# Four of sixteen expert pairs scattered to memory rows and gathered back, in a hybrid encoder on one Trainium2 core

## The chip, the cores and the metric

The kernel is one program on one core of a Trainium2 chip. Its time is the device time of one execution, in microseconds (us). TensorE is called PE here, VectorE DVE, ScalarE ACT, GpSimd POOL and SyncE SP; SP issues nearly all transfers of weights, POOL the gathers by a list of indices. All arithmetic is in 32-bit floats.

## The reference

Two layers over 512 tokens (two requests of 256) of width 1024. Each layer mixes tokens (two attentions, gated and projected back) and then runs a mixture of experts:

```python
h = rms_norm(x, ln_ffn)
g_logits = h @ w_gr + b_gr                      # 4 groups, the best one is taken
e_logits = (h @ w_er + b_er)                    # 32 experts, 8 in a group
top_v, top_i = top_k(e_in_group, 2)             # two experts inside the group
gate = softmax(g_logits)[group] * softmax(top_v)
for each token and each of its two experts e:
    out[token] += gate * ((silu(h @ w_gate[e]) * (h @ w_up[e])) @ w_down[e])
x = x + out
```

Here w_gate and w_up are 1024 x 256 for each expert, w_down 256 x 1024. The expert weights of a layer, 100.7 MB, are read once.

## The kernel before

The mixing half fills PE with products of split weights. It ends with eight chunks j of gated output (chunk weights are loaded two ahead into the ring, 12288 columns of 32-bit words in each of the 128 partitions) and with the output product by four parts of w_out. Then comes the routing: ACT writes the normed rows of each block of 128 tokens to `token_rows` in DRAM; DVE picks group and experts and ranks the tokens of each expert; PE and DVE turn the ranks into `idx`, for each slot of each pair of experts the token that sits there.

The expert stage handles 16 pairs r = 0..15, an iteration each; two pairs form one of 8 groups i. An expert has 64 slots, so a pair fills the 128 partitions, and slots without a token stay zero. For each pair:

- POOL clears a buffer of `xrows` and gathers the pair's token rows into it (L667, L669). There are four buffers.
- PE transposes the rows, 4 + 4 blocks (`row_transposes`, L1554), one pair ahead; DVE and ACT scale them on the way out of PSUM.
- PE multiplies by gate and up weights (`gate_up`, 32 products), ACT and DVE make the hidden rows (L878, L1241), PE transposes these (`hidden_transposes`, L1605) and multiplies by the down weights (`down`, 16 products).
- ACT (L889) and DVE (L1259) write the weighted result as a high and a low part into `y_parts`. DVE marks in `chosen` (L1249), one-hot, to which token each slot belongs.
- `combine` adds a group's results to their tokens: 8 units (4 token blocks x 2 halves of the width), each four products of 128 x 128 one-hots with 128 x 512 results, spread over the two iterations that follow the group; DVE adds each unit to x (L1207).

The weights of a pair are two loads of 2 MB (`load_gate_up`) and two of 1 MB (`load_down`). There is room for two pairs: slots 0 and 1 in the ring for even pairs, 2 and 3 in the arena for odd ones. SP loads the next pair's gate/up weights into a slot when the products from it are done, and the down weights likewise (L493, L498). SP takes its waits and loads strictly in the order of its code, and its transfers go through one queue. Before the stage, pair 0 and half of pair 1 are loaded as places come free, slots 2 and 3 after the last output product (`out_ps`), and the down weights of pair 1 only when the second gather has landed (L526).

The arena places overlap with those of the mixing half: slots 2 and 3 share columns with parts of the attention data and of w_out. Which load can start when follows from this. All kernel lines are of one hand-written order; semaphores with counted values tie the engines together. All products go through `mm` at L1275.

## Time and profile before

| | us |
|---|---|
| median of three runs | 1280.94 |
| lowest and highest run | 1276.05 and 1282.36 |
| profiled execution, first to last instruction | 1275.9 |

The profiled execution has no time of its own beside its span; what lies around the span is therefore read from the runs: the lowest is 0.15 us above it, the median 5.0 us.

How to read the rows below: a line of the timeline has the start, the duration, the engine, the kernel line, the operation with what it writes and reads, the count, and in brackets the idle time before it with what ended that. A row of the table by stretches has the busy time of each engine and the number of instructions, then PE's granted clock as a share of full speed, the busy share of the DMA engines and what they moved. An answer on transfers gives for each kind the issues, the size and the median time from the issue to the landing; where the row counts one issue, it is that one's own time.

### The profile page before, as it was taken

What the parts mean: (1) busy time and instruction counts of PE and PEld (TensorE: products, weight loads), DVE (VectorE), ACT (ScalarE), POOL (GpSimd) and SP (SyncE); (2) the same over time, 40 slices, a digit from 0 to 9 for tenths busy, and PEclk for the clock granted to TensorE, in tenths of its full rate; (3) what the DMA queues carried; (4) which work ended last, traced back from release to release, by engine and by line L of the source; (5) the groups of instructions that cost most, each with busy time, mean ns of one, the idle gap of its engine ahead of it and who ended that gap; (6) DMA issues with size and microseconds to landing.
All of it is one profiled execution on the core that took longest, in us unless ns stands there. A gap on an engine that the chain in (4) does not pass through costs nothing.

```text
span 1275.9 us, 16238 instructions
## 1 busy us (share of the span) xinstructions
PE 1227.7 (96%) x5914; PEld 820.4 (64%) x5914; DVE 553.9 (43%) x922; ACT 418.1 (33%) x878; POOL 259.0 (20%) x304
## 2 busy tenths in 40 slices
PE   5999999999988999999999999999999999999996
PEld 5976777888873444444588677688888644444443
DVE  3446444442462333433464554534443423443335
ACT  3426752221232222222252477322222322222222
POOL 4464630000002111100323656100010111111000
PEclk9999999999999999999999999999999899999998
DMA  9501015323447999999912100423351699999991
GB/s 304 185 2 50 1 50 162 90 82 131 163 197 295 420 420 420 419 420 422 361 28 99 51 1 1 142 80 93 99 231 67 226 413 419 419 419 420 420 403 73
DMA packets 110299, 277.43 MB, mean 217 GB/s; under 512 B 12272, under 2 KB 74224, under 8 KB 102032
## 3 DMA queue, kind: packets, MB, share of 16 engines
q1 hardware_dynamic: 102528, 257.96, 53.0%
q0 software_dynamic: 6400, 13.74, 3.2%
q10 hardware_dynamic: 1296, 4.72, 0.9%
q8 instruction: 48, 0.79, 0.3%
q14 instruction: 27, 0.22, 0.1%
HBM read 278.47 MB, written 8.40 MB: 225 GB/s over the span
## 4 chain that ended last, share of the span: by engine, by line
PE 86%; DMA 5%; DVE 3%; ACT 2%; issue 1%; DVEq 1%; POOL 1%; ACTq 1%; POOLq 0%; SPq 0%
PE bank L1275 80%; PE bank L1554 2%; DMA ring<-w_gate_up 2%; PE bank L1422 2%; DMA token_rows<-arena 1%; DMA ring<-w_in 1%; DMA arena<-token_rows,idx 1%; PE bank L1484 1%; DVE small L1068 1%; PE bank L1605 1%; ACTq L826 1%; DVE w_chunk_low L937 1%; ACT arena L819 0%; DVE arena L1064 0%; ACT w_chunk_high L688 0%
## 5 line engine op out<-in xcount | busy, mean ns | idle before, releaser
L1275 PE MATMUL bank<-arena 128*64 128x512 f32 (+4 forms) x1314 | 277.9, 512 | 4.7 <-ACT arena L784 2.4
L1275 PEld LDWEIGHTS bank<-arena 128*64 128x64 f32 (+2 forms) x1314 | 123.1, 148 | 137.6 <-issue 118.0
L1275 PE MATMUL bank<-ring,arena 128*64 128x512 f32 (+1 forms) x800 | 187.2, 599 | 1.5 <-DMA ring<-w_gate_up 0.8
L1275 PEld LDWEIGHTS bank<-ring,arena 128*64 128x64 f32 (+1 forms) x800 | 60.1, 140 | 114.2 <-issue 112.3
L1275 PE MATMUL bank<-y_parts,chosen 128*128 128x512 f32 x512 | 132.7, 403 | 0.0
L1207 DVE TENSOR_TENSOR x<-x,bank 128x512 f32<-128x512 f32 x128 | 87.8, 688 | 41.0 <-PE bank L1275 39.6
L1275 PEld LDWEIGHTS bank<-y_parts,chosen 128*128 128x128 f32 x512 | 91.9, 189 | 20.4 <-issue 3.3
L1275 PE MATMUL bank<-hT_gate_low,w_chunk_high 128*128 128x512 f32 x256 | 101.7, 397 | 1.5 <-issue 1.2
L1275 PE MATMUL bank<-hT_gate_high,w_chunk_low 128*128 128x512 f32 x256 | 101.2, 395 | 0.0
L1275 PE MATMUL bank<-hT_gate_high,w_chunk_high 128*128 128x512 f32 x256 | 101.2, 395 | 0.0
L1241 DVE TENSOR_TENSOR arena<-arena,bank 128x256 f32<-128x256 f32 x32 | 13.5, 421 | 192.4 <-ACT arena L878 192.4
L937 DVE TENSOR_TENSOR w_chunk_low<-ring,w_chunk_high 128x3072 fp32r<-128x3072 f32 x14 | 47.0, 3358 | 84.8 <-ACT w_chunk_high L688 84.8
L1259 DVE SCALAR_TENSOR_TENSOR y_parts<-bank,small,y_parts 128x512 fp32r<-128x512 f32 x64 | 48.1, 751 | 75.9 <-ACT y_parts L889 75.9
L889 ACT ACTIVATE y_parts<-bank,small 128x512 fp32r<-128x512 f32 x64 | 44.0, 687 | 111.4 <-PE bank L1275 111.4
L630 POOL TENSOR_TENSOR arena<-arena,small 128x1024 f32<-128x1024 f32 x32 | 62.7, 1958 | 76.3 <-DVE small L1053 75.9
L878 ACT ACTIVATE arena<-bank 128x256 f32<-128x256 f32 x32 | 12.3, 384 | 198.2 <-PE bank L1275 198.2
L667 POOL MEMSET arena<- 128x1024 f32 x24 | 22.9, 953 | 252.5 <-PE bank L1554 252.5
L688 ACT ACTIVATE w_chunk_high<-ring 128x3072 fp32r<-128x3072 f32 x14 | 38.8, 2770 | 88.6 <-DMA ring<-w_in 88.6
L1275 PEld LDWEIGHTS bank<-hT_gate_low,w_chunk_high 128*128 128x128 f32 x256 | 48.0, 188 | 14.3 <-issue 1.6
L648 POOL CAST tri_ones<-cst 128x256 fp32r<-128x256 f32 x2 | 0.8, 397 | 271.9 <-PE bank L1275 271.9
L1275 PEld LDWEIGHTS bank<-hT_gate_high,w_chunk_high 128*128 128x128 f32 x256 | 48.0, 188 | 11.7
L1275 PEld LDWEIGHTS bank<-hT_gate_high,w_chunk_low 128*128 128x128 f32 x256 | 48.0, 188 | 11.3
(222 smaller groups left out, 2067.8 us busy)
## 6 DMA issues: line engine op xcount, KB each, us to landing
ring<-w_gate_up SPq DMA_DIRECT2D x32, 2048.0 KB, 18.0
arena<-w_gate_up SPq DMA_DIRECT2D x32, 2048.0 KB, 18.1
ring<-w_down SPq DMA_DIRECT2D x32, 1024.0 KB, 17.0
arena<-w_down SPq DMA_DIRECT2D x32, 1024.0 KB, 17.7
ring<-w_in SPq DMA_DIRECT2D x34, 512.0 KB, 6.5
arena<-w_out SPq DMA_DIRECT2D x8, 1024.0 KB, 6.2
ring<-w_in SPq DMA_DIRECT2D x4, 1024.0 KB, 13.3
ring<-w_oa SPq DMA_DIRECT2D x16, 256.0 KB, 2.9
```

What stands on the lines that cost most here:

```text
L630: pool.tensor_tensor(p_, p_, rowinv[:, n % 2, :].unsqueeze(2).broadcast_to([P, C, S]), ALU.mult).then_inc(prob_ready, 1)
L667: pool.memset(xrows[:, r % 4, :], 0.0)
L688: act.activation(part.flat_high, part.flat, ACT.Copy).then_inc(w_high, 1)
L826: act.drain().then_inc(exp_done, 1)
L889: act.activation(y_parts[r // 2 % 2][:, 0, n, half * 512:(half + 1) * 512], bank[4 + half][:, :], ACT.Copy, scale=w_slot[:, r:r + 1]).then ...
L937: dve.tensor_tensor(part.flat_low, part.flat, part.flat_high, ALU.subtract).then_inc(w_low, 1)
L1207: dve.tensor_tensor(part, part, bank[LAST_BANKS[n % 4] if i == GROUPS - 1 else 6 + n % 2][:, :], ALU.add).then_inc(combine_done, 1)
L1241: dve.tensor_tensor(hid[:, n, :], silu[:, n, :], bank[2][:, F:2 * F], ALU.mult).then_inc(hid_done, 1)
L1259: dve.scalar_tensor_tensor(out=y[:, 1, n, cols], in0=bank[4 + half][:, :], scalar=w_slot[:, r:r + 1], in1=y[:, 0, n, cols], op0=ALU.mult, ...
L1275: return pe.matmul(out, lhsT, rhs, start=first, stop=last)
L1422: m = pe.transpose(bank[4 + b][:, (k * 2 + i) * P:(k * 2 + i + 1) * P], soft[:, m_ % 2, 2 * b + i, k * P:(k + 1) * P], ident)
L1554: m = pe.transpose(bank[u][:, k * P:(k + 1) * P], xrows[:, r % 4, at:at + P], ident)
```

## The change

Pairs 0 to 3 (NS = 4, groups 0 and 1; together the eight experts of the first group of the router) no longer go through `chosen`, `y_parts` and `combine`. ACT writes their weighted results whole into `sent` (two buffers where `chosen` lies), POOL scatters these rows to a DRAM array `choice_rows` of 2 x 512 rows, one half for a token's first and one for its second choice (`send`). A slot without a token, and in the way back a choice that belongs to another pair or pass, has an index beyond the bounds and moves nothing. In the iterations after NS, POOL gathers for each of the four blocks of tokens the two choices back into two cleared buffers (`fetch_back`), and DVE adds them to x. Four small products of `flag_parts` tell which choice a slot holds, and DVE makes the two lists of indices. `choice_rows` is filled once, in layer 0, with rows of the inputs by four transfers on SP's queue.

The arena is laid out anew: slots 2 and 3 lie first, `xrows` behind them, and only two of its four buffers serve the pairs' rows; the others take the rows that come back. The places of `y_parts`, unused at first, hold a third set of gate/up weights (`extra`), that of pair 2. Gate/up of pair 4 follows pair 0's products, that of pair 3 pair 1's, and from pair 5 on the order is as before. w_down is stored so that a partition's part is one row of 8 KB (two of 4 KB before), and the loads that run beside the routing are cut into rows of 4 KB (`ROUTING_ROW`). In the diff the indentation is shortened and the no-operations behind waits are left out.

```diff
+slots23, slots23_at = take(2 * SLOT)
 xrows_, _ = take(4 * D)
-slots23, slots23_at = take(2 * SLOT)
...
+out3_high_at = slots23_at + SLOT
+merged_at = out3_high_at + 4 * T
...
-merged = split_rows("merged_high", cT_at), split_rows("merged_low", qk_at)
+merged = split_rows("merged_high", merged_at), split_rows("merged_low", qk_at)
...
+back = xrows[:, 2:4, :]
+extra = [arena[:, at:at + 4096] for at in (soft_at, hT_at)]
+sent = arena[:, chosen_at:chosen_at + 4 * T].rearrange("p (b d) -> p b d", b=2)
...
+ROUTING_ROW = 4096
+GATE_UP_AFTER = {0: 4, 1: 3}
...
+            if j == 1 and l == 0:
+                for k in range(2):
+                    for b, y in enumerate((x_prompt, x_sample)):
+                        sp.dma_start(choice_rows[k * T + b * S:k * T + (b + 1) * S, :], y[0, :, :]).then_inc(choice_filled, 16)
...
+        def load_gate_up(e, b, row_bytes=None):
+            dst = slot[b][:, 0:4096] if b < 4 else extra[b - 4]
             src = w_gate_up[bass.ds(l, 1), bass.ds(e, 1)].rearrange("a b p n -> (a b p) n")
-            sp.dma_start(slot[s][:, 0:4096], src).then_inc(gate_up_in[s], 16)
-            src = w_down[bass.ds(l, 1), bass.ds(e, 1)].rearrange("a b (k p) d -> p (a b k) d", p=P)
-            sp.dma_start(slot[s][:, 4096:6144].rearrange("p (k d) -> p k d", k=FC), src).then_inc(down_in[s], 16)
+            sp.dma_start(dst, src, max_dma_last_dim=row_bytes).then_inc(gate_up_in[b], 16)
+        def load_down(e, b, row_bytes=None):
+            src = w_down[bass.ds(l, 1), bass.ds(e, 1)].rearrange("a b p n -> (a b p) n")
+            sp.dma_start(slot[b][:, 4096:6144], src, max_dma_last_dim=row_bytes).then_inc(down_in[b], 16)
+        def gate_up_of(r, row_bytes=None):
+            for e in range(2):
+                load_gate_up(2 * r + e, 4 + e if r == 2 else 2 * (r % 2) + e, row_bytes)
+        def down_of(r, row_bytes=None):
+            for e in range(2):
+                load_down(2 * r + e, 2 * (r % 2) + e, row_bytes)
...
         load_gate_up(1, 1)
+        load_gate_up(2, 2)
+        load_down(2, 2)
...
         sp.wait_ge(out_ps, l * 8 + 8)
-        for i in (2, 3):
-            load_gate_up(i, i)
+        load_gate_up(3, 3, ROUTING_ROW)
+        load_down(3, 3, ROUTING_ROW)
+        sp.wait_ge(router_ps, l * C + C)
+        load_gate_up(5, 5, ROUTING_ROW)
+        sp.wait_ge(rows_out, (l + 1) * (16 * C))
+        load_gate_up(4, 4, ROUTING_ROW)
         sp.wait_ge(passes_ready, l + 1)
         n_pass = sp.value_load(passes[0:1, 0:1], min_val=1, max_val=MAX_PASS)
...
-        sp.wait_ge(rows_in[1], sp.snap(groups_before) * 8 + 16)
-        for i in (2, 3):
-            load_down(i, i)
+            for r in range(PAIRS):
+                nxt = GATE_UP_AFTER.get(r, r + 2)
+                if r != 2 and nxt < PAIRS:
+                    sp.wait_ge(gate_up_ps, seen * (2 * PAIRS) + (2 * r + 4))
+                    gate_up_of(nxt)
+                if r + 2 < PAIRS:
+                    sp.wait_ge(y_ps, seen * (4 * PAIRS) + (4 * r + 8))
+                    down_of(r + 2)
...
+            def gather(r):
+                if r >= 2:
+                    pool.wait_ge(xs_ps, seen * (2 * PAIRS) + (2 * r - 2))
+                    pool.memset(xrows[:, r % 2, :], 0.0)
+                    pool.drain()
+                pool.indirect_dma_start(out=xrows[:, r % 2, :], out_offset=None, in_=token_rows,
+                                        in_offset=bass.IndirectOffsetOnAxis(ap=idx[:, r:r + 1], axis=0),
+                                        bounds_check=T - 1, oob_is_err=False).then_inc(rows_in[r % 2], 16)
+            def send(r):
+                if r == 0:
+                    pool.wait_ge(choice_filled, 16 * 4)
+                    pool.wait_ge(w_slot_ready, seen + 1)
+                pool.wait_ge(y_high, seen * (2 * PAIRS) + (2 * r + 2))
+                pool.indirect_dma_start(out=choice_rows, out_offset=bass.IndirectOffsetOnAxis(ap=idx_send[:, r:r + 1], axis=0),
+                                        in_=sent[:, r % 2, :], in_offset=None,
+                                        bounds_check=2 * T - 1, oob_is_err=False).then_inc(rows_sent[r % 2], 16)
+            def fetch_back(c):
+                if c == 0:
+                    for b in range(2):
+                        pool.wait_ge(rows_sent[b], seen * (8 * NS) + 8 * NS)
+                    pool.wait_ge(back_ready, seen + 1)
+                else:
+                    pool.wait_ge(back_done, seen * C + c)
+                    for k in range(2):
+                        pool.memset(back[:, k, :], 0.0)
+                    pool.drain()
+                for k in range(2):
+                    pool.indirect_dma_start(out=back[:, k, :], out_offset=None, in_=choice_rows,
+                                            in_offset=bass.IndirectOffsetOnAxis(ap=idx_back[:, k, c:c + 1], axis=0),
+                                            bounds_check=2 * T - 1, oob_is_err=False).then_inc(back_in[k], 16)
+            for r in range(3):
+                gather(r)
             for r in range(PAIRS):
-                if r >= 4:
-                    pool.wait_ge(xs_ps, seen * (2 * PAIRS) + (2 * r - 6))
-                    pool.memset(xrows[:, r % 4, :], 0.0)
-                    pool.drain()
-                pool.indirect_dma_start(out=xrows[:, r % 4, :], out_offset=None, in_=token_rows,
-                                        in_offset=bass.IndirectOffsetOnAxis(ap=idx[:, r:r + 1], axis=0),
-                                        bounds_check=T - 1, oob_is_err=False).then_inc(rows_in[r % 4], 16)
-            for b in range(4):
-                pool.wait_ge(xs_ps, seen * (2 * PAIRS) + (2 * (PAIRS - 4 + b) + 2))
+                if r + 3 < PAIRS:
+                    gather(r + 3)
+                if r < NS:
+                    send(r)
+                if NS <= r < NS + C:
+                    fetch_back(r - NS)
+            pool.wait_ge(back_done, seen * C + C)
+            for k in range(2):
+                pool.memset(back[:, k, :], 0.0)
+            for b in range(2):
+                pool.wait_ge(xs_ps, seen * (2 * PAIRS) + (2 * (PAIRS - 2 + b) + 2))
...
+                if 2 <= r < NS:
+                    act.wait_ge(rows_sent[n], seen * (8 * NS) + 16 * (r // 2))
                 for half in range(2):
                     act.wait_ge(y_ps, seen * (4 * PAIRS) + (4 * r + 2 * half + 6))
+                    if r < NS:
+                        act.activation(sent[:, n, half * 512:(half + 1) * 512], bank[4 + half][:, :], ACT.Copy,
+                                       scale=w_slot[:, r:r + 1]).then_inc(y_high, 1)
+                        continue
                     act.activation(y_parts[r // 2 % 2][:, 0, n, half * 512:(half + 1) * 512], bank[4 + half][:, :], ACT.Copy,
...
+            dve.tensor_scalar(flag_parts, one_pair[:, 0, :, 0:NS], -float(T), None, ALU.mult)
...
-                if i >= 1:
+                if i - 1 >= G0:
                     add_combined(seen, i - 1, range(4 * n, 4 * n + 4))
+                if r == 1:
+                    step(dve.tensor_tensor(slot_rank, key[:, :, :, 0], key[:, :, :, 1], ALU.min))
+                    dve.tensor_scalar(not_here, slot_rank, float(BLK), float(2 * T), ALU.is_ge, ALU.mult)
+                    step(dve.tensor_scalar(slot_rank, slot_rank, 0.0, float(2 * T), ALU.is_lt, ALU.mult))
+                    dve.tensor_tensor(not_here, not_here, slot_rank, ALU.add)
+                    step(dve.tensor_reduce(elsewhere, pen[:, :, 0:SENT], AX.X, ALU.max))
+                    step(dve.tensor_scalar(elsewhere, elsewhere, 0.0, float(2 * T), ALU.is_lt, ALU.mult))
+                    step(dve.tensor_tensor(elsewhere, elsewhere, token, ALU.add))
+                    step(dve.tensor_tensor(not_here, not_here, elsewhere.unsqueeze(1).broadcast_to([P, 2, C]), ALU.add))
+                    for k in range(2):
+                        dve.tensor_scalar(idx_back[:, k, :], not_here[:, k, :], float((k + 1) * T), None, ALU.add)
+                    dve.drain().then_inc(back_ready, 1)
+                if NS < r <= NS + C:
+                    c = r - NS - 1
+                    dve.drain()
+                    for k in range(2):
+                        dve.wait_ge(back_in[k], seen * (16 * C) + 16 * (c + 1))
+                        step(dve.tensor_tensor(x[:, c, :], x[:, c, :], back[:, k, :], ALU.add))
+                    dve.drain().then_inc(back_done, 1)
...
-                dve.tensor_tensor(chosen[:, i % 2, n], iota.unsqueeze(1).broadcast_to([P, C, P]),
-                                  t_slot[:, r, :].unsqueeze(2).broadcast_to([P, C, P]), ALU.is_equal).then_inc(pick_ready, 1)
+                if r >= NS:
+                    if r in (NS, NS + 2):
+                        dve.wait_ge(rows_sent[(r - NS) // 2], seen * (8 * NS) + 8 * NS)
+                    dve.tensor_tensor(chosen[:, i % 2, n], iota.unsqueeze(1).broadcast_to([P, C, P]),
+                                      t_slot[:, r, :].unsqueeze(2).broadcast_to([P, C, P]), ALU.is_equal).then_inc(pick_ready, 1)
...
+                    dve.scalar_tensor_tensor(out=idx_send[:, :], in0=bank[6][:, 2 * PAIRS:2 * PAIRS + NS], scalar=float(T),
+                                             in1=t_slot[:, 0:NS, 0], op0=ALU.add, op1=ALU.add)
-                for half in range(2):
...
+            for c in range(C):
+                m = mm(bank[6][:, 2 * PAIRS:2 * PAIRS + NS], at_slot_r[:, 0, c, :], flag_parts[:, c, :], c == 0, c == C - 1)
...
-            if r >= 1:
-                pe.wait_ge(y_low, seen * (2 * PAIRS) + 2 * r)
+            if 1 <= r <= NS:
+                pe.wait_ge(y_high, seen * (2 * PAIRS) + 2 * r)
+            elif r > NS:
+                pe.wait_ge(y_low, seen * (2 * LATE) + 2 * (r - NS))
...
-    arrays["w_down"] = np.ascontiguousarray(inputs["w_down"])
+    arrays["w_down"] = np.ascontiguousarray(inputs["w_down"].reshape(L, NE, FC, P, D).swapaxes(2, 3).reshape(L, NE, P, FC * D))
...
```

The order of SP's loads, from the last chunk of the mixing half into the stage, in the kernel before:

```order
L483 DMA ring<-w_gate_up 128x4096 [waits merge_ps]
L487 DMA ring<-w_down 128x2x1024
L450 DMA arena<-w_out 128x4x512 [waits merge_ps]
L450 DMA arena<-w_out 128x4x512
L483 DMA ring<-w_gate_up 128x4096
L487 DMA ring<-w_down 128x2x1024 [waits out_ps]
L483 DMA arena<-w_gate_up 128x4096 [waits out_ps]
L483 DMA arena<-w_gate_up 128x4096
L523 TENSOR_LOAD passes [waits passes_ready]
L523 ISA x2
L525 ISA
L487 DMA arena<-w_down 128x2x1024 [waits rows_in1]
```

And in the changed kernel (ring is slots 0 and 1; arena is slots 2 and 3 and the third set):

```order
L512 DMA ring<-w_gate_up 128x4096 [waits merge_ps]
L516 DMA ring<-w_down 128x2048
L473 DMA arena<-w_out 128x4x512 [waits merge_ps]
L473 DMA arena<-w_out 128x4x512
L512 DMA ring<-w_gate_up 128x4096
L512 DMA arena<-w_gate_up 128x4096
L516 DMA arena<-w_down 128x2048
L516 DMA ring<-w_down 128x2048 [waits out_ps]
L512 DMA arena<-w_gate_up 128x4x1024 [waits out_ps]
L516 DMA arena<-w_down 128x2x1024
L512 DMA arena<-w_gate_up 128x4x1024 [waits router_ps]
L512 DMA arena<-w_gate_up 128x4x1024 [waits rows_out]
```

Slot 2's two loads have moved ahead of the output product, slot 3's down weights ahead of the routing, and two gate/up loads of pair 2 are new there.

PE from pair 2's first products to its down products, before; `arena` and `ring` are weights, `y_parts` and `chosen` the combining operands:

```order
L1275 MATMUL bank<-ring,arena 64x512 x7
L1554 MATMUL bank<-cst,arena 128x128 [waits xs_done0,rows_in3]
L1554 MATMUL bank<-cst,arena 128x128 x3
L1566 REGISTER_ALU
L1275 MATMUL bank<-y_parts_96,chosen 128x512 [waits y_low]
L1275 MATMUL bank<-y_parts_96,chosen 128x512 x3
L1605 MATMUL bank<-cst,arena 128x128 [waits hid_done]
L1605 MATMUL bank<-cst,arena 128x128
L1554 MATMUL bank<-cst,arena 128x128 [waits xs_done1]
L1554 MATMUL bank<-cst,arena 128x128 x3
```

The same place in the changed kernel:

```order
L1724 REGISTER_ALU [waits gate_up_in5,gate_up_in4]
L1400 MATMUL bank<-arena 64x512 [waits xs_done0]
L1400 MATMUL bank<-arena 64x512 x7
L1400 MATMUL bank<-arena 64x512 [waits xs_done1]
L1400 MATMUL bank<-arena 64x512 x7
L1679 MATMUL bank<-cst,arena 128x128 [waits xs_done0,rows_in1]
L1679 MATMUL bank<-cst,arena 128x128 x3
L1735 MATMUL bank<-cst,arena 128x128 [waits hid_done]
L1735 MATMUL bank<-cst,arena 128x128
L1679 MATMUL bank<-cst,arena 128x128 [waits xs_done1]
```

The combining products between the transposes are gone, and pair 2's products wait for the third set.

DVE in iteration 5 of the changed kernel, from the hidden product on (`back_in` counts the back gathers, `y_high` ACT's copies; in the kernel before four additions stand where the two are):

```order
L1342 TENSOR_TENSOR arena<-arena,bank 128x256 [waits silu_done]
L1334 REGISTER_ALU
L1335 TENSOR_TENSOR arena<-bank,small 128x512 [waits xs_ps]
L1363 ISA
L1364 TENSOR_TENSOR x<-x,arena 128x1024 [waits back_in0]
L1364 TENSOR_TENSOR x<-x,arena 128x1024 [waits back_in1]
L1372 TENSOR_TENSOR chosen<-cst,small 128x512
L1384 SCALAR_TENSOR_TENSOR y_parts_97<-bank,small,y_parts_97 128x512 [waits y_high]
```

The two waits for back gathers stand ahead of the one-hot marks, the low parts and the next hidden product.

## Rows read from the trace of the kernel before

**Rows 1.** The page's first line.

```profile
span 1275.9 us, 16238 instructions
```

**Rows 2.** Table by stretches, in the expert stage of layer 0.

```profile
460.00:480.00 20.00, 20.00 (x96) 9.01 (x96) 8.57 (x13) 4.26 (x11) 3.02 (x4) 1.00 1.02 420
```

**Rows 3.** Timeline of PE: pairs 0 to 3 of layer 0, one wait in layer 1.

```profile
400.28 1.04 PE L1275 MATMUL bank<-weight_parts,at_slot_r 128*128 128x32 f32 x8
...
405.57 7.04 PE L1275 MATMUL bank<-arena 128*64 128x512 f32 x32
...
418.04 7.04 PE L1275 MATMUL bank<-ring,arena 128*64 128x512 f32 x32
...
427.36 0.38 PE L1605 MATMUL bank<-cst,arena 128*128 128x128 f32 x2
...
433.45 7.04 PE L1275 MATMUL bank<-arena 128*64 128x512 f32 x32
...
1165.57 7.09 PE L1275 MATMUL bank<-ring,arena 128*64 128x512 f32 x32 [0.75 <-DMA ring<-w_gate_up]
```

**Rows 4.** Timeline of SP: issues of gate/up for pairs 2, 13 and 14.

```profile
400.22 0.90 SPq L483 DMA_DIRECT2D ring<-w_gate_up  x2
...
563.98 0.89 SPq L483 DMA_DIRECT2D arena<-w_gate_up  x2
...
579.40 0.89 SPq L483 DMA_DIRECT2D ring<-w_gate_up  x2
```

**Rows 5.** Landings: pair 2's second load; pair 13's two; pair 14's both.

```profile
ring<-w_gate_up SPq DMA_DIRECT2D x1, 2048.0 KB, 14.7
...
arena<-w_gate_up SPq DMA_DIRECT2D x1, 2048.0 KB, 17.8
...
arena<-w_gate_up SPq DMA_DIRECT2D x1, 2048.0 KB, 22.2
...
ring<-w_gate_up SPq DMA_DIRECT2D x2, 2048.0 KB, 19.4
```

**Rows 6.** Transfers from 420 to 620 us: gathers' queue (packets, MB, share); landings.

```profile
q0 software_dynamic: 1440, 2.42, 3.3%
...
arena<-token_rows,idx POOLq DMA_INDIRECT x9, 10.9
```

**Rows 7.** Chain of waits at layer 0's routing; DVE's index row of the timeline.

```profile
374.59 9.88 DMA token_rows<-arena
...
385.58 4.24 DMA arena<-token_rows,idx
...
383.18 0.17 DVE L1219 TENSOR_SCALAR idx<-bank 128x16 int32<-128x16 f32 x1 [1.59 <-PE bank L1275]
```

**Rows 8.** Timelines of DVE and POOL: idle time, marks, parts, 128x1024 operation, clearing.

```profile
425.56 0.42 DVE L1241 TENSOR_TENSOR arena<-arena,bank 128x256 f32<-128x256 f32 x1 [5.81 <-ACT arena L878]
...
380.06 1.36 DVE L1188 TENSOR_TENSOR at_slot_r<-cst,small 128x512 fp32r<-128x512 f32 x3
...
432.71 0.75 DVE L1259 SCALAR_TENSOR_TENSOR y_parts<-bank,small,y_parts 128x512 fp32r<-128x512 f32 x1 [1.34 <-ACT y_parts L889]
...
638.74 1.34 DVE L910 SCALAR_TENSOR_TENSOR arena<-x,small,lns 128x1024 f32<-128x1024 f32 x1
...
428.30 0.95 POOL L667 MEMSET arena<- 128x1024 f32 x1 [10.90 <-PE bank L1554]
430.15 0.99 POOL L669 DMA_INDIRECT arena<-token_rows,idx  x1 [0.89 <-issue]
```

**Rows 9.** DRAM-to-DRAM copies (timeline, landing); chunk 2 at ACT and PE.

```profile
41.93 4.18 POOL L586 DMA_DIRECT2D bias_rows<-bias_by_rel  x8 [1.53 <-DMA bias_by_rel<-arena]
...
bias_rows<-bias_by_rel POOLq DMA_DIRECT2D x8, 256.0 KB, 6.4
...
208.11 2.77 ACT L688 ACTIVATE w_chunk_high<-ring 128x3072 fp32r<-128x3072 f32 x1 [8.15 <-DMA ring<-w_in]
...
215.93 0.40 PE L1275 MATMUL bank<-hT_gate_low,w_chunk_high 128*128 128x512 f32 x1
```

More of the change, by code:

```diff
@@ L46 @@
 GROUPS = NE // 4
+NS = 4
+G0 = NS // 2
+SENT = NS // 4
 SLOT = 6144
@@ L104, in encoder_kernel @@
         token_rows = nc.dram_tensor("token_rows", [T, D], F32, kind="Internal").ap()
+        choice_rows = nc.dram_tensor("choice_rows", [2 * T, D], F32, kind="Internal").ap()
         bias_rows = nc.dram_tensor("bias_rows", [H, P, 4 * P], F32, kind="Internal").ap()
@@ L140, in encoder_kernel @@
         idx = sb("idx", [P, PAIRS], I32)
+        idx_send = sb("idx_send", [P, NS], I32)
+        idx_back = sb("idx_back", [P, 2, C], I32)
         passes = sb("passes", [P, 1], I32)
@@ L341, in encoder_kernel @@
         table_ready, table_ps, table_done = sem("table_ready"), sem("table_ps"), sem("table_done")
-        rows_out, rows_in = sem("rows_out"), [sem(f"rows_in{b}") for b in range(4)]
-        gate_up_in = [sem(f"gate_up_in{i}") for i in range(4)]
+        rows_out, rows_in = sem("rows_out"), [sem(f"rows_in{b}") for b in range(2)]
+        rows_sent, back_in = [sem(f"rows_sent{b}") for b in range(2)], [sem(f"back_in{k}") for k in range(2)]
+        rows_clear = sem("rows_clear")
+        choice_filled = sem("choice_filled")
+        back_ready, back_done = sem("back_ready"), sem("back_done")
+        gate_up_in = [sem(f"gate_up_in{i}") for i in range(6)]
         down_in = [sem(f"down_in{i}") for i in range(4)]
@@ L1253, in _ @@
                             dve.tensor_reduce(w_slot, bank[6][:, 0:2 * PAIRS].rearrange("p (h r) -> p r h", h=2), AX.X, ALU.add)
+                            dve.scalar_tensor_tensor(out=idx_send[:, :], in0=bank[6][:, 2 * PAIRS:2 * PAIRS + NS], scalar=float(T),
+                                                     in1=t_slot[:, 0:NS, 0], op0=ALU.add, op1=ALU.add)
                             dve.drain().then_inc(w_slot_ready, 1)
-                        for half in range(2):
+                        for half in range(2 if r >= NS else 0):
                             cols = slice(half * 512, (half + 1) * 512)
@@ L1588, in gate_up @@
                     i, n = r // 2, r % 2
+                    at = 4 if r == 2 else 2 * n
+                    loads, before = (1, 0) if r == 2 else (GROUPS, i) if n else (GROUPS - 1, max(i - 1, 0))
                     for e in range(2):
-                        pe.wait_ge(gate_up_in[2 * n + e], seen * (16 * GROUPS) + (16 * i + 16))
+                        pe.wait_ge(gate_up_in[at + e], seen * (16 * loads) + (16 * before + 16))
                     for k in range(KD):
```

102 lines of the change are left out of this document (58 added, 44 removed).

## The prediction

> **What bounds the kernel now.** I read the page's line on the span first, then the table by stretches. In the expert stage PE is busy 20.00 of 20.00 us, and the DMA engines stand at a share of 1.02 and 420 GB/s [rows 1, 2]. PE and the weight transfers run abreast, so a product saved on PE is worth only what the weights can follow.
>
> The PE timeline gives PE's pace. Pair 1 has no combining products and takes 418.04 - 405.57 = 12.47 us; pair 2 carries the first ones and takes 433.45 - 418.04 = 15.41 us [rows 3], the period from then on, so pair 13 starts near 587.5. SP's issues and their landings give the weights' pace. The gate/up loads of pair 13 are issued at 563.98 and 0.45 us later and land after 17.8 and 22.2 us [rows 4, 5]: at 581.8 and 586.6, the last 0.9 us before PE needs it. In layer 1 PE once waits 0.75 us for such a load [rows 3]. The limit is already touched.
>
> Prices of the stream. The two landings lie 4.85 us apart, so a pair's gate/up weights cost 9.7. Pair 14's landings average 19.4; its second, 2.2 later (half of 22.2 - 17.8), lands at 579.85 + 21.55 = 601.4: 14.8 us after pair 13's, with no row gather between. A pair's down weights thus cost 14.8 - 9.7 = 5.1. With a gather in each period the stream just held PE's 15.41, so a gather costs 0.6.
>
> **The change part by part, one layer.**
>
> *PE.* The combining products of groups 0 and 1 go, 2 x 8 units x 4 products, from iterations 2 to 5. These get the period of pair 1: 4 x (15.41 - 12.47) = 11.8 us less. Four small flag products join the slots' weights; eight of that kind took 1.04 [rows 3], so +0.5. PE alone would gain 11.3. ScalarE's copies stay as many. DVE gets a dozen small index operations, ten of them in iteration 1, after which it stood idle 5.81 us [rows 8]: nothing; without that cover 12 x 0.17 [rows 7] = 2 us.
>
> *The weight stream.*
> - Pair 2's gate/up is loaded during routing, so what must flow after pair 0's first products is shorter by -9.7.
> - Four sends of as many rows as a gather: no scatter is in the trace; bounds 0 (hidden in gaps) and 1.2 each (double); I take a gather's 0.6: +2.4.
> - Eight back gathers. Nine gathers moved 2.42 MB [rows 6], 269 KB or 66 rows each; four pairs' rows come back in eight pieces, 33 rows each. By bytes 0.3, by issues 0.6; nearer the bytes, 0.4: +3.2.
> - Down weights lie in 8 KB rows where 4 KB stood: between nothing and gate/up's rate (4.85 for a pair instead of 5.1); half of 14 x 0.25: -1.7.
> - The first load in the stage was issued at 400.22 while down weights still landed; its second half took 14.7 us [rows 4, 5]. On an emptier queue it would take at best 9.7 - 0.45 + 4.2, the landing of a gather alone [rows 7], 13.5: 0 to 1.2 less, -1.0, as that queue is now empty.
> - SP asks for pair 5's gate/up only after pair 3's first products, near 438; what was asked for from 400.2 (gate/up of 4 and 3, down of 2, 3 and 4, rows) has flowed by about 437: an idle 0.9, bounds 0 and 2: +0.9.
>
> Sum -5.9. PE may run ahead by this plus the slack that it had, 0.9 in layer 0 and none in layer 1: 6.8 and 5.9, together 12.7. The rest of PE's 11.3 per layer turns into waits for gate/up loads.
>
> *Routing.* In layer 0 the chain runs through the last write of token rows, 9.88 us, and the first gather, 4.24 [rows 7]. The loads against the write now come in 4 KB rows; it may land earlier, but DVE's indices, ready at 383.35, then hold the gather, which started at 385.58 some 1.1 us after the write: at most 1.1 us gained, and I take it. Against that 4.2 MB more travel until about 389, beside the first gather: it took 4.24 alone and 10.9 in the stage [rows 6, 7], so 0 to 6.7 more; near the lower end, since the rows are small and the load almost done: +1.2 in each layer. Four POOL memsets move behind the last mixing products, 370 to 374, before POOL has other work: nothing, or 1 us if DVE's chain there suffers. Both layers +1.3.
>
> By the Trainium skill (DMA: Bandwidth & Descriptors, Queues, rings and completion order) a DMA engine goes round its queues packet by packet. The gather's 4.24 us alone against 10.9 agrees. By it shorter weight rows shorten the write's wait, which the indices then hide.
>
> *The fill.* In layer 0 SP copies 4.2 MB from DRAM to DRAM behind chunk 1, from about 177. Chunk 2 is asked for later in the same queue and landed at 208.1; ScalarE's conversion takes 2.77, DVE's about 3.4, and PE takes it at 215.93 [rows 9]: 1.6 us to spare. The trace's like copies are eight of 256 KB from 41.93 on, the last issued near 45.6 and landing some 6.4 later [rows 9]: 2.1 MB in 10 us, 210 GB/s. So 4.2 MB take 10 (at 420) to 20 us, and at 20 they push chunk 2 by some 4: 0 to 2.5 us, I take +1.
>
> The Trainium skill (DMA: Bandwidth & Descriptors, Latency and other measured facts) gives 207 to 214 GB/s for copies between HBM tensors. The 210 agrees; by the page alone the fill costs the 2.5.
>
> Sum: -12.7 + 1.3 + 1.0 = -10.4 us, from a span of 1275.9 to 1265.5. The span equals the lowest run (1276.05); the median, 1280.94, is 5 us above it, and I take the difference off the median: 1270.5, say 1271.
>
> **Rivals.** *The back gathers become the chain.* DVE waits for a chunk's two back gathers inside an iteration; behind that wait stand its one-hot marks and low parts and then the next hidden product, for which PE waits. POOL fetches the next chunk only when DVE has added the last. One round: two memsets and the gap 2.8 [rows 8], the second issue 1.3 later, 10.9 to land, an addition 1.4 (a 128x1024 operation took 1.34): 16.4 us, against a pair's 15.4 to 16.1. The last send leaves 2 us into iteration 4; 10.9 to land, two issues, 10.9, one addition: the first chunk is done 27 us into iteration 4, 2.1 into iteration 6. Three rounds later DVE still marks the slots (1.36), the one-hots and both low parts (0.7 + 2 x 0.75) and multiplies (0.45): ready 2.1 + 49.2 + 4.0 = 55.3 us after iteration 6 begins. PE wants it for the hidden transposes of iteration 9, three periods of 16 and 427.36 - 418.04 = 9.3 us later: 57.3. So 2 us are spare. If each second gather lands one gate/up load (4.85) after the first, four times, the chain is 19.4 longer and 17.4 late: PE loses 17.4 and gains 11.3, +6 per layer, 1281 + 12 + 2 = 1295. The kernel gets slower once each landing is more than (2 + 11.3) / 4 = 3.3 us late. For it: landings of 10.9 where 4.24 were possible. Against it: half the rows, and a stalled PE asks for fewer weights.
>
> By the Trainium skill's rule on packets (same section) two gathers could need two turns; no row shows two in flight under load.
>
> *DMA follows after all.* Sends and gathers fit into gaps, the 8 KB rows bring their full rate: PE's 11.3 stand, 1281 - 22.6 + 1 = 1259. For it: almost no wait for weights now. Against it: 0.9 us of slack.
>
> *The rows eat the early load.* Sends and back gathers at twice what I took, 1.2 and 0.8: 5.6 more per layer, and of 12.7 there remain 1.5: 1281 - 1.5 + 2.3 = 1282, no change. For it: a scatter is not in the trace.
>
> **How the numbers follow.** The forecast 0.54, its own range 1264 to 1277; DMA follows 0.14; eaten 0.16; the back chain 0.16. No change is within 0.5%, 6.4 us (1274.5 to 1287.3), about what a measurement of this kernel can tell. Of the forecast 0.45 is faster and 0.09 the same; DMA follows is faster; eaten the same; of the chain 0.13 slower, 0.03 the same: faster 0.59, same 0.28, slower 0.13. The range reaches to DMA following and to the milder chain: 1258 to 1286.
>
> **What would show it.** Right: iterations 2 to 5 without combining products, 12 to 13 us each; then PE waits of 0.5 to 1 us before gate/up products, released by gate/up loads, in several of the iterations 5 to 12; the stage 5 to 7 us shorter in each layer. Wrong: PE waiting for DVE's hidden product in iterations 7 to 9 with DVE held by back gathers (the chain); no PE wait for weights (DMA follows); waits that sum to 11 us (eaten); a PE wait for chunk 2 near 216 of over 2 us (the fill).

## The result, and the profile after

The changed kernel takes 1330.72 us (median of 4 runs, 1329.48 to 1332.31), the kernel before beside it 1279.93 (4 runs): ratio 1.0398, interval 1.0379 to 1.0417. It is 4% slower, where 1271 was forecast. A run's time lies 1.8 to 1.9 us above its own span here (1332.31 over 1330.5), so the profiled execution of the kernel before, with its span of 1275.9, stands for a run of about 1277.8 (an estimate), some 2 us below the median, and not for the lowest run. The page of the changed kernel, its span, POOL's queue of transfers and two groups of instructions (busy time, mean ns, then the idle time before them), which answer to [rows 1, 6]:

```profile
span 1330.5 us, 15828 instructions
...
q0 software_dynamic: 9856, 18.62, 3.9%
...
L716 POOL DMA_INDIRECT arena<-token_rows,idx x32 | 35.9, 1121 | 162.7 <-issue 124.8
...
L1364 DVE TENSOR_TENSOR x<-x,arena 128x1024 f32<-128x1024 f32 x16 | 19.6, 1225 | 107.2 <-DMA arena<-choice_rows,idx_back 106.9
```

Two idle times stand out: POOL stood 124.8 us ahead of row gathers (L716) for "issue", 38.9 in the kernel before, and DVE 106.9 us ahead of its additions (L1364) for back gathers.

To find the place I set side by side when DVE forms the hidden product of pairs 0 and 15 (timeline of DVE; the first product of each layer and the last). All columns are us; "sem" and the names behind it are the experiments below.

| | before | changed | sem | sem, no back | sem, one load later |
|---|---|---|---|---|---|
| pair 0, layer 0 | 400.43 | 404.09 | 405.30 | 403.99 | 399.94 |
| stage, layer 0 (pair 0 to 15) | 225.39 | 249.91 | 223.19 | 219.66 | 222.75 |
| from there to pair 0, layer 1 | 398.00 | 401.67 | 401.62 | 401.60 | 398.79 |
| stage, layer 1 | 226.65 | 249.12 | 222.95 | 218.03 | 223.07 |

The stages lose 24.5 and 22.5 us, and on the way to each stage 3.7 more pass than before: with 0.3 at the end these are the 54.6 us between the two spans. The medians lie 50.8 apart. Windows of layer 0's stage in the changed kernel (length, then busy time and count of PE, PEld, DVE, ACT, POOL; PE's granted clock, DMA share, GB/s), answering to [rows 2]:

```profile
460.00:480.00 20.00, 17.98 (x87) 6.38 (x84) 2.03 (x4) 3.97 (x9) 3.97 (x4) 1.00 1.02 426
480.00:500.00 20.00, 8.07 (x34) 5.30 (x30) 7.46 (x10) 1.91 (x6) 3.04 (x3) 0.74 1.01 422
500.00:580.00 80.00, 66.01 (x292) 32.26 (x292) 30.67 (x45) 12.38 (x30) 19.50 (x19) 0.91 0.80 311
600.00:640.00 40.00, 40.00 (x195) 18.45 (x190) 14.16 (x23) 7.63 (x18) 4.76 (x5) 1.00 0.99 411
```

From 480 to 500 PE is busy 8.07 of 20 us, at a clock of 0.74; then the weights too are no longer asked for at full rate (share 0.80), and from 600 on all is as before. PE's timeline says for what it waited, answering to [rows 3]:

```profile
474.44 7.09 PE L1400 MATMUL bank<-ring,arena 128*64 128x512 f32 x32 [1.54 <-DMA ring<-w_gate_up]
...
494.11 3.47 PE L1400 MATMUL bank<-y_parts,chosen 128*128 128x512 f32 x8 [11.22 <-DVE y_parts L1384]
...
517.49 0.64 PE L1735 MATMUL bank<-cst,arena 128*128 128x128 f32 x2 [4.48 <-DVE arena L1342]
...
537.26 3.11 PE L1400 MATMUL bank<-y_parts,chosen 128*128 128x512 f32 x8 [4.38 <-DVE y_parts L1384]
...
561.50 0.69 PE L1735 MATMUL bank<-cst,arena 128*128 128x128 f32 x2 [5.13 <-DVE arena L1342]
```

In layer 0 the periods from pair 5 to pair 9 take 26.85, 22.40, 20.68 and 23.32 us instead of 15.4 each. The waits for DVE make up 25.2 of these 31.6 us. Most of the rest lies behind them: there eight combining products take 3.1 to 3.5 us, against 2.12 at 510.89, since PE's granted clock has fallen in the wait, to 0.50 from 490 to 495 (1.2 GHz, the lower of its two levels).

DVE's timeline at the first of these waits: it is held by the back gathers, and low parts, marks and the hidden product stand behind them.

```profile
487.50 1.23 DVE L1364 TENSOR_TENSOR x<-x,arena 128x1024 f32<-128x1024 f32 x1 [18.70 <-DMA arena<-choice_rows,idx_back]
491.31 1.23 DVE L1364 TENSOR_TENSOR x<-x,arena 128x1024 f32<-128x1024 f32 x1 [2.58 <-DMA arena<-choice_rows,idx_back]
492.70 0.69 DVE L1372 TENSOR_TENSOR chosen<-cst,small 128x512 fp32r<-128x512 f32 x1 [0.17 <-issue]
493.31 1.41 DVE L1384 SCALAR_TENSOR_TENSOR y_parts<-bank,small,y_parts 128x512 fp32r<-128x512 f32 x2
494.63 0.41 DVE L1342 TENSOR_TENSOR arena<-arena,bank 128x256 f32<-128x256 f32 x1
```

So far this is the rival "the back gathers become the chain". But it was to cost 6 us per layer. POOL's timeline shows the rest, answering to [rows 8]: L714 clears a row buffer, L716 gathers rows, L729 sends, L748 fetches back, L745 clears the back buffers.

```profile
440.35 1.00 POOL L729 DMA_INDIRECT choice_rows<-arena,idx_send  x1 [0.30 <-issue]
444.32 0.95 POOL L714 MEMSET arena<- 128x1024 f32 x1 [2.98 <-PE bank L1679]
454.44 1.02 POOL L716 DMA_INDIRECT arena<-token_rows,idx  x1 [9.16 <-issue]
455.76 1.01 POOL L729 DMA_INDIRECT choice_rows<-arena,idx_send  x1 [0.30 <-issue]
456.79 0.95 POOL L714 MEMSET arena<- 128x1024 f32 x1
472.03 1.02 POOL L716 DMA_INDIRECT arena<-token_rows,idx  x1 [14.29 <-DMA choice_rows<-arena,idx_send]
473.35 1.00 POOL L748 DMA_INDIRECT arena<-choice_rows,idx_back  x1 [0.30 <-issue]
474.66 0.99 POOL L748 DMA_INDIRECT arena<-choice_rows,idx_back  x1 [0.30 <-issue]
475.65 0.96 POOL L714 MEMSET arena<- 128x1024 f32 x1
492.22 1.18 POOL L716 DMA_INDIRECT arena<-token_rows,idx  x1 [15.61 <-issue]
493.40 1.86 POOL L745 MEMSET arena<- 128x1024 f32 x2
503.99 0.99 POOL L748 DMA_INDIRECT arena<-choice_rows,idx_back  x1 [8.73 <-issue]
505.29 0.99 POOL L748 DMA_INDIRECT arena<-choice_rows,idx_back  x1 [0.30 <-issue]
506.27 0.98 POOL L714 MEMSET arena<- 128x1024 f32 x1
513.79 2.02 POOL L716 DMA_INDIRECT arena<-token_rows,idx  x1 [6.54 <-issue]
515.81 1.85 POOL L745 MEMSET arena<- 128x1024 f32 x2
525.04 0.99 POOL L748 DMA_INDIRECT arena<-choice_rows,idx_back  x1 [7.38 <-issue]
```

In the kernel before, a gather starts 0.89 us after its clearing ends [rows 8]; here the gap is 6.5 to 15.6. The landings of layer 0 (least, median, most us from issue) tell what ends it: sends 10.8, 13.3, 15.4; back gathers 7.5, 8.0, 16.6; row gathers 10.4 at the median. The send of 455.76 takes 15.4 and lands at 471.2, and the gather starts at 472.03; the back gather of 474.66 takes 16.6 and lands at 491.3, the gather starts at 492.22. And the row gather of 492.22 takes 10.9 and is in at 503.1, the next back gathers start at 503.99. Each gather behind a clearing waits until what POOL issued before it has landed; the second of two back gathers, with no clearing ahead of it, follows the first after 0.30. Between clearing and gather stands one instruction more: a drain.

By the Trainium skill (Perfetto Trace Analysis, DMA Instruction — SWDGE (GPSIMD)) the profiler ends such an instruction when its descriptors are written, not when the data have moved. The rows agree, with 1.0 us busy against landings of 7.5 to 16.6 for the back gathers, and so POOL looks idle here.

### The profile page after: what moved, and what is told of

The parts are those of the page before. It is cut to its first block, busy times and chain, and to the rows that moved or that the text cites. A ratio compares the mean times of both kernels' runs of the same rounds, so it can differ in the third digit from the quotient of the medians.

```text
span 1330.5 us, 15828 instructions
## 1 busy us (share of the span) xinstructions
PE 1218.3 (92%) x5794; PEld 809.1 (61%) x5794; DVE 535.5 (40%) x906; ACT 418.1 (31%) x878; POOL 301.9 (23%) x344
## 4 chain that ended last, share of the span: by engine, by line
PE 70%; issue 12%; DVE 5%; DMA 4%; POOLq 2%; POOL 2%; ACT 2%; DVEq 1%; ACTq 1%; SPq 0%
PE bank L1400 65%; PE bank L1547 2%; PE bank L1679 2%; DMA arena<-w_gate_up 1%; DMA arena<-token_rows,idx 1%; DMA arena<-choice_rows,idx_back 1%; POOLq L715 1%; POOLq L746 1%; DMA ring<-w_in 1%; PE bank L1609 1%; DVE small L1168 1%; PE bank L1735 1%; ACTq L920 1%; DVE w_chunk_low L1037 1%; ACT arena L913 0%
## 5 line engine op out<-in xcount | busy, mean ns | idle before, releaser
L1400 PE MATMUL bank<-arena 128*64 128x512 f32 (+4 forms) x1378 | 292.4, 517 | 5.6 <-ACT arena L878 2.4
L1400 PEld LDWEIGHTS bank<-arena 128*64 128x64 f32 (+2 forms) x1378 | 128.6, 149 | 147.5 <-issue 128.2
L1400 PE MATMUL bank<-ring,arena 128*64 128x512 f32 (+1 forms) x736 | 175.0, 605 | 3.8 <-DMA ring<-w_gate_up 3.3
L1400 PE MATMUL bank<-y_parts,chosen 128*128 128x512 f32 x384 | 110.0, 436 | 28.3 <-DVE y_parts L1384 28.3
L1400 PEld LDWEIGHTS bank<-y_parts,chosen 128*128 128x128 f32 x384 | 76.6, 209 | 47.9 <-DVE y_parts L1384 21.1
L1342 DVE TENSOR_TENSOR arena<-arena,bank 128x256 f32<-128x256 f32 x32 | 13.4, 418 | 188.0 <-ACT arena L972 188.0
L1307 DVE TENSOR_TENSOR x<-x,bank 128x512 f32<-128x512 f32 x96 | 65.3, 686 | 37.7 <-PE bank L1400 37.1
L716 POOL DMA_INDIRECT arena<-token_rows,idx x32 | 35.9, 1121 | 162.7 <-issue 124.8
L1364 DVE TENSOR_TENSOR x<-x,arena 128x1024 f32<-128x1024 f32 x16 | 19.6, 1225 | 107.2 <-DMA arena<-choice_rows,idx_back 106.9
L989 ACT ACTIVATE y_parts<-bank,small 128x512 fp32r<-128x512 f32 x48 | 33.0, 687 | 88.3 <-PE bank L1400 88.3
L714 POOL MEMSET arena<- 128x1024 f32 x28 | 26.8, 956 | 145.4 <-PE bank L1679 145.4
L1679 PE MATMUL bank<-cst,arena 128*128 128x128 f32 x256 | 43.9, 301 | 12.8 <-DMA arena<-token_rows,idx 12.8
## 6 DMA issues: line engine op xcount, KB each, us to landing
arena<-w_gate_up SPq DMA_DIRECT2D x36, 2048.0 KB, 13.4
ring<-w_gate_up SPq DMA_DIRECT2D x28, 2048.0 KB, 13.3
```

Of the source, the lines that this page charges most:

```text
L714: pool.memset(xrows[:, r % 2, :], 0.0)
L716: pool.indirect_dma_start(out=xrows[:, r % 2, :], out_offset=None, in_=token_rows, in_offset=bass.IndirectOffsetOnAxis(ap=idx[:, r:r + 1], ...
L989: act.activation(y_parts[r // 2 % 2][:, 0, n, half * 512:(half + 1) * 512], bank[4 + half][:, :], ACT.Copy, scale=w_slot[:, r:r + 1]).then ...
L1307: dve.tensor_tensor(part, part, bank[LAST_BANKS[n % 4] if i == GROUPS - 1 else 6 + n % 2][:, :], ALU.add).then_inc(combine_done, 1)
L1342: dve.tensor_tensor(hid[:, n, :], silu[:, n, :], bank[2][:, F:2 * F], ALU.mult).then_inc(hid_done, 1)
L1364: step(dve.tensor_tensor(x[:, c, :], x[:, c, :], back[:, k, :], ALU.add))
```

## The experiments

*Theory D*: POOL's drain waits for every transfer that POOL has started. *Rival Q*: the start of an indirect transfer waits while others are in flight. *Rival B*: the landings alone make the round.

**The drains replaced by a count (sem).** At both places, in front of a row gather and of the back gathers:

```diff
-    pool.memset(xrows[:, r % 2, :], 0.0)
-    pool.drain()
+    pool.memset(xrows[:, r % 2, :], 0.0).then_inc(cleared, 1)
+    pool.wait_ge(cleared, seen * CLEARS + clears)   # clearings so far
```

> The changed kernel with one edit: in POOL's loop the two drains (behind the clearing of a row buffer and behind that of the back buffers) become a count: each clearing adds to a semaphore, and POOL waits for that count before it starts the gather. Theory D: POOL's drain waits for every transfer that POOL has started, so a row gather stands behind the sends' or back gathers' landing and the next back gathers behind the row gather's landing (8 + 10 us of a 21.6 us round). Then each gather starts about 1 us after its clearing ends, POOL's idle time before row gathers falls from 125 us by 'issue' to under 40, a round falls to 13 to 17 us, the 13 us that PE waited for the hidden product in layer 1 and most waits for y_parts go, and the time is 1265 to 1290. Rival Q: the start of an indirect transfer itself waits until few are in flight: gaps and time stay as they are, 1325 to 1335. Rival B: the landings of the back gathers alone make the round: the gaps before row gathers go, but PE still waits over 15 us in each layer, 1300 to 1330.

Measured: 1280.37 us, 0.9991 of the kernel before (0.9976 to 1.0007), 50 less than the changed kernel. POOL's timeline, from its first back gathers on:

```profile
463.93 1.00 POOL L762 DMA_INDIRECT arena<-choice_rows,idx_back  x1 [2.85 <-DMA choice_rows<-arena,idx_send]
465.23 0.99 POOL L762 DMA_INDIRECT arena<-choice_rows,idx_back  x1 [0.30 <-issue]
470.76 0.95 POOL L715 MEMSET arena<- 128x1024 f32 x1 [4.54 <-PE bank L1693]
472.52 0.99 POOL L730 DMA_INDIRECT arena<-token_rows,idx  x1 [0.81 <-POOL arena L715]
481.80 1.84 POOL L715 MEMSET arena<- 128x1024 f32 x2 [8.28 <-DVEq L1379]
484.45 0.99 POOL L762 DMA_INDIRECT arena<-choice_rows,idx_back  x1 [0.81 <-POOL arena L715]
...
501.44 0.99 POOL L762 DMA_INDIRECT arena<-choice_rows,idx_back  x1 [0.81 <-POOL arena L715]
...
518.06 0.99 POOL L762 DMA_INDIRECT arena<-choice_rows,idx_back  x1 [0.81 <-POOL arena L715]
```

The row gather of 472.52 starts 0.81 us after its clearing with two back gathers in flight: Q falls. The first round takes 20.5 us instead of 30.6 (473.35 to 503.99), the next two 17.0 and 16.6, not 21.0 and 21.8 (503.99, 525.04, 546.88). PE's waits for the hidden product come to 2.4 and 1.9 us in the two layers, 11.5 and 13.4 in the changed kernel, and those for the low parts in `y_parts`, 15.6 and 12.7 there, are gone. B falls too: with back gathers that land after 11.4 us at the median, against 8.0 in the changed kernel, the rounds hide. The two drains were replaced together; what either costs alone was not separated.

**Without the back gathers and their additions**, that part of the result left out; with the drains, and with the count.

```diff
-    if NS <= r < NS + C:
-        fetch_back(r - NS)
```

> The changed kernel without the back gathers and DVE's additions of them, so that the first four pairs' part of the result is left out; the sends and the drains stay. It prices the back gathers' chain with all that stands behind it. All theories that blame the round of back gathers expect 1260 to 1272: the sum of the prediction without the 3.2 us of back gathers per layer, and some 3 us more in the routing of each layer. Theory D expects row gathers 4 to 7 still delayed to each send's landing (gaps of 3 to 14 us before them), without a wait of PE, since they are asked for three pairs ahead. Rival: the sends themselves, or the weights, hold PE: 1290 or more.

> As the one without back gathers and their additions (that part of the result is left out), and with the count in place of the drains. Theory D: the gaps before row gathers 4 to 7 fall to about 1 us, and the time agrees with that of the kernel without back gathers within 5 us, 1258 to 1272. If sends alone cost through the drains, it is over 5 us faster than that one.

Measured: 1272.35 (0.9929, 0.9901 to 0.9957) with the drains and 1271.59 (0.9922, 0.9894 to 0.9951) with the count. They are equal within the intervals, the first 0.4 above what was expected; yet with the drains the gaps are there:

```profile
457.75 0.95 POOL L714 MEMSET arena<- 128x1024 f32 x1 [0.79 <-PE bank L1673]
471.38 1.02 POOL L716 DMA_INDIRECT arena<-token_rows,idx  x1 [12.68 <-issue]
```

Late row gathers are harmless by themselves here, since they are asked for three pairs ahead: PE waits for none but the first of each layer. The drains cost 50 us because two of them stand in the round that DVE, and through it PE, waits for. Without drains the back gathers cost 1280.37 - 1271.59 = 8.8 us.

**The drain in the kernel before**: first the same count there, then the drain again with a copy that POOL starts ahead of each clearing.

```diff
+    pool.dma_start(touched[r * 64:(r + 1) * 64, :], x_prompt[0, 0:64, :]).then_inc(touch_done, 16)
     pool.memset(xrows[:, r % 4, :], 0.0)
     pool.drain()
```

> The kernel before with the same edit: a count in place of the drain between the clearing of a row buffer and its gather. There each drain has nothing of POOL's in flight behind it but in iteration 0 (3.45 us instead of 0.9 before the fifth gather). Theory D: that one gap falls to about 1 us, the others stay, and the time stays within 5 us of the kernel before, 1275 to 1285. If a drain cost something by itself, the gaps of 0.9 us would fall too, still at no gain, since no engine waits for these gathers.

> The kernel before, with one thing added to POOL's loop: ahead of each clearing in front of a row gather (twelve per layer) POOL starts a copy of 256 KB from DRAM to a DRAM buffer that nothing reads. Nothing waits for it but, at the end of the loop, POOL. Theory D (POOL's drain waits for every transfer that POOL has started, of whatever kind): the idle time of 0.9 us between a clearing and its gather grows to what is left of the copy's landing, 3 to 10 us, while the gathers, asked for three pairs ahead, still hold nobody up; the time grows only by the copies' bytes, 0 to 14 us, 1280 to 1295. Rival (only indirect transfers, or only many at once, hold the next gather): the 0.9 us stays.

Measured with the count: 1280.24 (0.9997, 0.9981 to 1.0014). The trace of the kernel before had one long gap, not among the rows shown, behind four gathers issued at once:

```profile
391.09 0.95 POOL L667 MEMSET arena<- 128x1024 f32 x1 [0.47 <-PE bank L1554]
395.49 0.99 POOL L669 DMA_INDIRECT arena<-token_rows,idx  x1 [3.45 <-issue]
```

With the count it is 0.81, although the fourth gather, started at 389.71, is still in flight: it lands after 4.6 us, at 394.3:

```profile
391.74 0.95 POOL L668 MEMSET arena<- 128x1024 f32 x1 [1.05 <-PE bank L1556]
393.51 1.00 POOL L671 DMA_INDIRECT arena<-token_rows,idx  x1 [0.81 <-POOL arena L668]
```

Measured with the copies: 1294.04 (1.0112, 1.0085 to 1.0139). The copies land 5.6 us after issue at the median, and the gather follows them:

```profile
443.99 0.55 POOL L669 DMA_DIRECT2D touched<-x_prompt  x1 [7.80 <-PE bank L1559]
444.53 0.98 POOL L670 MEMSET arena<- 128x1024 f32 x1
450.53 1.05 POOL L672 DMA_INDIRECT arena<-token_rows,idx  x1 [5.02 <-issue]
```

So a plain copy holds the drain as an indirect transfer does. SP's loads do not: they were in flight at a share of 1.02 [rows 2] behind gaps of 0.89 [rows 8], and so it is ahead of the gathers of 460.97 and 476.36 in that trace. PE waits for no row behind a copy; it waits for weights (4.8 and 7.0 us in the two layers), and the stages are 6.8 and 7.9 us longer, 0.6 for each of the twelve copies.

**The early loads.** With the count in place, pair 2's gate/up not during routing: behind pair 0's products; both loads behind the first row gather; only the second of them there.

```diff
-    load_gate_up(4, 4, ROUTING_ROW)      # during routing, when token rows are written
...
+    sp.wait_ge(rows_in[0], sp.snap(passes_before) * (8 * PAIRS) + 16)
+    load_gate_up(4, 4, ROUTING_ROW)
```

> The kernel with the count in place of the drains, but pair 2's gate/up loads are asked for after pair 0's first products, ahead of pair 4's, so that no third pair is loaded during routing. By the price that the prediction gave a pair's gate/up (9.7 us of the weight stream) the stage grows by up to 9.7 per layer, while routing gives back 3.6 to 5: 1285 to 1294. Rival: the weights do not bound the stage here, and only the gain in routing shows: 1270 to 1277.

> The kernel with the count in place of the drains, and pair 2's two early gate/up loads issued only when the first row gather has landed, not during routing. Theory R: those loads, beside the write of token rows and the first gather, are what makes the first products start later than in the kernel before (5 us later in layer 0, 3.6 more in layer 1), while the DMA engines then stand at 0.41 for 14 us. Then PE's wait for the first gather falls from 6.4 to about 4 us in layer 0, the loads fill the gap behind it, no new wait for them appears in pair 2, and the time falls by 4 to 8 us, to 1272 to 1276. Rival: the moved 4 MB are missed later in the stage, as longer waits for gate/up loads: 1278 to 1284.

> The kernel with the count in place of the drains, and of pair 2's two early loads the second one behind the first row gather's landing, the first one still during routing. The run with both behind it gained 5 us in layer 0's routing and lost as much to waits for gate/up loads in pairs 3 to 9. If the first row gather is held by the bytes that are in flight beside it, one load leaves it about 1 to 2 us late instead of 3 to 5, and one load in routing fills DMA time that was empty before: 1274 to 1279. If bytes only move from one place to the other: 1279 to 1282.

Measured: without early loads 1293.86 (1.0105, 1.0084 to 1.0127), each stage 11.8 us longer than with the count alone, at the upper end of what was expected. Both loads late 1279.66 (1.0001, 0.9985 to 1.0017): pair 0 starts 5.1 us earlier in layer 0, but PE waits 5.1 us there for arena loads of gate/up instead of 1.7, and the stages grow by 4.3 and 4.8. Theory R holds for the start and falls for the gain: the bytes move, and the stream keeps its length. One load late: 1273.37 (0.9954, 0.9934 to 0.9975), faster than both kernels. Its starts are within 0.8 us those of the kernel before, at no cost in the stages (the table's last column): one load fits into routing beside the write and the first gather. The first two row gathers of layer 0 land after 4.9 us at the median, 8.7 with both loads in routing.

**The back gathers later**, in iterations 11 to 14, or 8 to 11, the count in place; then with the loads above.

```diff
-    if NS <= r < NS + C:
-        fetch_back(r - NS)
+    if BACK <= r < BACK + C:      # 11, or 8; DVE's additions one iteration behind
+        fetch_back(r - BACK)
```

> The kernel with the count in place of the drains, and the four rounds of back gathers in iterations 11 to 14 (additions in 12 to 15) instead of 4 to 7. Theory W: with the drains gone the back gathers cost 5 us per layer because their bytes stand in the weight stream while PE runs its short pairs, not because DVE waits. Late in the stage, where the last weights run out, they cost half or less: 1273 to 1278. Rival: DVE's wait for them holds products wherever they stand, and at the end the last additions are late for the next norm: 1281 to 1290.

> The two moves together, late early loads and back gathers in iterations 11 to 14, on the kernel with the count in place of the drains. If the two gains add up: 1266 to 1271, which would be the forecast of 1271. If both only lengthen the same weight stream: 1275 to 1281.

> The kernel with the count in place of the drains, and the rounds of back gathers in iterations 8 to 11 (additions in 9 to 12). In iterations 11 to 14 the expert stages got 3.1 and 1.7 us shorter, but PE waited 10.8 us in the next layer for POOL's splitting of its first weights, which stands behind the last additions, and 3.9 us for a low part of y. In 8 to 11 POOL is done long before: the stages' gain stays and the wait goes, 1274 to 1279. If the gain came from the place at the very end alone: 1279 to 1284.

> Both: one early load behind the first row gather, back gathers in iterations 8 to 11, and the count in place of the drains. If both gains stand: 1268 to 1275. If one weight stream bounds both: 1276 to 1281.

Measured: 1293.0 in iterations 11 to 14 (1.0106, 1.0084 to 1.0128), 1291.58 with both loads late (1.0098, 1.0079 to 1.0116); both lie above every range that was expected. In iterations 11 to 14 the stages are 3.1 and 1.7 us shorter than with the count alone, but PE's timeline at the start of layer 1 shows what was behind:

```profile
657.53 0.68 PE L1415 MATMUL bank<-w_in_low,hT_in_high 128*128 128x416 f32 x1 [10.78 <-POOL w_in_low L619]
```

In POOL's code the splitting of the next layer's weights stands behind the wait for the last addition. In iterations 8 to 11 it is 1278.72 (0.9991, 0.9978 to 1.0004), with one load late 1273.64 (0.9942, 0.9925 to 0.9959). The 10.8 us are gone, and the stages (222.5 and 223.0) are hardly shorter than with the count alone (223.2 and 223.0). The time lies at the edge of both expectations; by the stages the second one holds: the gain came from the place at the very end. The kernel with one load late gains nothing from the later place (1273.64 against 1273.37), though its time lies in the range that was given for both gains.

## Why the prediction was wrong

The step that failed is in the first rival's sum: "two memsets and the gap 2.8". The gap of 0.89 was read as a price of the drain that goes with every gather. It is what a drain takes when nothing of POOL's is in flight. So the round was taken to hide behind PE with 2 us to spare, and the forecast's own sum has no term for it. The change puts sends and back gathers in flight ahead of drains, so the gap became a landing, twice in a round: 1.3 to the second issue, some 8.5 until it has landed and the row gather starts, 11.2 until that has landed and the next back gathers start, 21 together. The first round is late as well, and longer (30.6): the last send left at 455.76, 8 us into iteration 4 (first product at 447.79) instead of 2, since a gather ahead of it waited for the send before. Thus a rival of 0.16 became the case, at 24.5 and 22.5 us per layer instead of 6, and the side was wrong. The sign that the prediction named for this rival, PE waiting for DVE while back gathers hold DVE, is there, from iteration 6 on (7 to 9 were named). With the count in place the sum holds for the second and third round: 16.4 was worked out, 17.0 and 16.6 were measured. The first takes 20.5, as its two back gathers need 13.1 and 15.1 us to land. PE hardly waits, and rounds hide, as the forecast had it.

That accounts for 50 us. The kernel with the count is still 9 above the forecast. By the traces it is 13: the stages became 2.2 and 3.7 us shorter where 6.8 and 5.9 were forecast, the stages' starts came 4.9 and 3.6 later where 1.3 in all was forecast, and the fill's 1.0 did not come. (The trace of the kernel before belongs to a run below the median, which accounts for most of the difference.) The terms that were mis-sized:

- PE's part was right: pair 0 takes 13.11 from hidden product to hidden product instead of 12.66 (+0.45, forecast +0.5), pairs 3 and 4 take 12.47, and a wait for gate/up loads ends the short pairs (3.5 us at once in layer 0, where several of 0.5 to 1 were expected).
- An early pair was worth 11.8 us in the stage, not 9.7; this alone would have made the kernel faster than forecast.
- Back gathers: 3.2 per layer forecast, 3.5 and 4.9 measured (223.19 - 219.66, 222.95 - 218.03).
- Without them the stages gain 5.7 and 8.6, where the stream's sum without these 3.2 gives 10.0 and 9.1. Which of its smaller terms (sends, down rows, the idle queue) is off was not separated.
- Routing, the largest: 1.3 for both layers forecast, with the first gather "near the lower end" since the load beside it was "almost done"; 3.7 in each measured. The load was not done: from 386 to 392 the DMA engines stand at a share of 1.02 (0.59 before), and the first two gathers land after 8.9 us at the median (4.7 for the first four before). Layer 0's wait for the first row gather, before and in the changed kernel (us in total, times, longest):

```profile
PE bank L1554 <- DMA arena<-token_rows,idx: 3.7, 1, 3.7
```

```profile
PE bank L1679 <- DMA arena<-token_rows,idx: 6.7, 1, 6.7
```

- The fill cost nothing: PE takes chunk 2 at 215.97 (215.93 before), and neither trace has a wait of PE between 199.1 and 232.
- The sum of the rival "DMA follows" leaves out the 1.3 of routing; with it, it gives 1261 instead of 1259.

The profile held a warning: the 3.45 us gap at 395.49 beside gaps of 0.89. Same operations at another duration are a question that should have been asked before a sum was built on the shorter one.

## What to carry to other kernels

A drain is priced by what its engine has in flight, not by the rows of a kernel in which nothing is; before new transfers go onto a queue, go through every drain behind them and replace by a count on the instruction that is really meant. A chain with one engine's wait inside another's iteration should be summed with every release on it as late as the slowest row allows. Loads moved ahead pay only while the time that they move into has idle transfer engines: here one load did, two held up the first gather.

## Not expected of the hardware

- A drain on POOL held the next instruction until POOL's own transfers had landed, indirect or plain: gaps of 3 to 16 us instead of 0.8 to 0.9. SP's transfers did not hold it.
- Sends of as many rows as a pair's gather took 10.8 to 15.4 us to land beside the weight stream, and back gathers of about half the rows 7.5 to 16.6.
